# MLPs without a memset of their banks and with the first evictions ahead of splits, softplus ahead of splits, first loads in quarters

### What is the reference?

```python
def first_block(x, ...):
    for layer in range(DEPTH):
        h = rms_norm(x, norm_mix_pre[layer])
        ...
        x = x + rms_norm(m, norm_mix_post[layer])
        h = rms_norm(x, norm_mlp_pre[layer])
        x = x + rms_norm(sq_relu_mlp(h, mlp_w1[layer], mlp_w2[layer]), norm_mlp_post[layer])
    return x

def sq_relu_mlp(x, w1, w2):
    h = jax.nn.relu(x @ w1)
    return (h * h) @ w2

def stick_breaking(q, k, v, valid):
    ...
        z = jnp.einsum('bqhd,bshd->bhqs', qb, k).astype(jnp.float32) * dh ** -0.5
        ok = ((kpos[None, :] < qpos[:, None]) & valid[None, :])[None, None]
        log_1m = jnp.where(ok, -jax.nn.softplus(z), 0.0)
        after = lax.cumsum(log_1m, axis=3, reverse=True) - log_1m
        w = jnp.where(ok, jnp.exp(jax.nn.log_sigmoid(z) + after), 0.0)
        return jnp.einsum('bhqs,bshd->bqhd', w.astype(v.dtype), v)
    ...
```

### What does the change do?

The bank memset of each MLP is gone; instead the first matmul into each bank of the down products of step 0 starts the accumulation. At step 0 of an MLP VectorE takes the first pair of up tiles out of PSUM before it splits more weights. In the stick-breaking steps softplus stands before the split (VectorE), and the sigmoid after the rounding (ScalarE). The loads of x go in quarters, one of them on SyncE's queue; the gains go first and alone, the other parameters after x; the first chunk comes in two halves with a semaphore for the first, chunk 1 waits for one quarter of x, and identity and constants are loaded by SyncE after chunk 2. The copy of the meta tokens moves from the start into mixer_a.

```diff
--- before.py
+++ after.py
@@ -253,6 +253,8 @@
 
 
 N_PARAM = param_plan()
+
+N_GAINS = sum(n for at, n in PARAMS.values() if at < PARAMS["a_q_norm"][0])
 
 
 def pack_params(inputs):
@@ -450,7 +452,7 @@
 
 SEMAPHORES = (
     "chunk_arrived_0 chunk_arrived_1 chunk_arrived_2 "
-    "x_loaded_0 x_loaded_1 params_loaded identity_loaded constants_loaded constants_2_loaded "
+    "x_loaded_0 x_loaded_1 x_loaded_2 x_loaded_3 gains_loaded first_half_arrived params_loaded identity_loaded constants_loaded constants_2_loaded "
     "distance_written bias_loaded result_written "
     "half_done part_done weights_rounded weights_split act_evac dve_evac "
     "act_order dve_order constants_set "
@@ -460,7 +462,7 @@
     "inner_squared inner_summed inner_root inner_scaled inner_rounded inner_low "
     "unit_scored unit_biased unit_topped unit_exped unit_weighted unit_turned unit_copied unit_weighed "
     "y_ready y_rounded y_low y_low_pool "
-    "up_relued hidden_squared hidden_rounded hidden_split banks_zeroed "
+    "up_relued hidden_squared hidden_rounded hidden_split "
     "a_padded a_zeroed a_convolved a_conv_scaled a_k_roped a_k_spread_act a_k_spread_dve a_q_roped "
     "c_zeroed c_blocks c_gates_turned c_gelu_in c_gelu_out c_hid_out c_projected c_cmp_scored c_cmp_topped c_cmp_exped "
     "c_cmp_weighted c_cmp_turned c_cmp_copied "
@@ -688,16 +690,24 @@
     return banks[n], slice((m % 2) * SEQ, (m % 2 + 1) * SEQ) if m < KD - 2 else slice(0, SEQ)
 
 
-def sync_program(nc, t, s, weights, out_d, n_chunks):
+def sync_program(nc, t, s, weights, x_d, const_d, at_ident, out_d, n_chunks):
     sp = nc.sync
     arrived = (s.chunk_arrived_0, s.chunk_arrived_1, s.chunk_arrived_2)
+    sp.dma_start(t.xT[:, 2:4, X1], x_d[:, 2:4, :]).then_inc(s.x_loaded_1, 16)
     for c in range(n_chunks):
         if c == 1:
-            sp.wait_ge(s.x_loaded_0, 16)
-            sp.wait_ge(s.x_loaded_1, 16)
+            sp.wait_ge(s.x_loaded_2, 16)
         if c >= RING:
             sp.wait_ge(s.weights_split, 2 * (c - RING + 1))
+        if c == 0:
+            for half, sem in ((0, s.first_half_arrived), (1, arrived[0])):
+                part = slice(half * HALF * P, (half + 1) * HALF * P)
+                sp.dma_start(t.ring[:, 0, part], weights[0][:, part]).then_inc(sem, 16)
+            continue
         sp.dma_start(t.ring[:, c % RING, :], weights[c]).then_inc(arrived[c % RING], 16)
+        if c == RING - 1:
+            sp.dma_start(t.ident[:, :], const_d[:, at_ident:at_ident + P]).then_inc(s.identity_loaded, 16)
+            sp.dma_start(t.con[:, :], const_d[:, 0:at_ident]).then_inc(s.constants_loaded, 16)
     for n in range(2):
         sp.wait_ge(s.final_scaled, 2 * n + 2)
         sp.dma_start(out_d[:, 4 * n:4 * n + 4], t.sq[:, 4 * n:4 * n + 4, X1]).then_inc(s.result_written, 16)
@@ -716,7 +726,10 @@
         while self.n < min(halves, self.plan.halves):
             n, chunk = self.n, self.n // 2
             raw = t.ring[:, chunk % RING, (n % 2) * HALF * P:(n % 2 + 1) * HALF * P]
-            nc.scalar.wait_ge(arrived[chunk % RING], 16 * (chunk // RING + 1))
+            if n == 0:
+                nc.scalar.wait_ge(s.first_half_arrived, 16)
+            else:
+                nc.scalar.wait_ge(arrived[chunk % RING], 16 * (chunk // RING + 1))
             if n >= SPLITS:
                 nc.scalar.wait_ge(s.half_done, n - SPLITS + 1)
             nc.scalar.copy(t.w_high[:, n % SPLITS, :], raw).then_inc(s.weights_rounded, 1)
@@ -731,7 +744,7 @@
         self.upto(self.plan.consumed_by(self.plan.end[group] + n) + SPLITS)
 
 
-def scalar_program(nc, t, sig, x_d, params_d, const_d, const2_d):
+def scalar_program(nc, t, sig, x_d, params_d, const2_d):
     act, s = nc.scalar, sig.s
     bank = t.bank
     weights = WeightRounder(nc, t, s, sig.plan)
@@ -861,11 +874,11 @@
 
     def mixer_a():
         def ready(k):
-            act.wait_ge(s.x_loaded_0 if k < 4 else s.x_loaded_1, 16)
+            act.wait_ge((s.x_loaded_0, s.x_loaded_1, s.x_loaded_2, s.x_loaded_3)[k // 2], 16)
 
         def room(k):
             weights.upto(k + 2 if k < 4 else sig.plan.consumed_by(6 * (k - 3)) + SPLITS)
-        act.wait_ge(s.params_loaded, 16)
+        act.wait_ge(s.gains_loaded, 16)
         round_first("a", t.param("norm_mix_pre")[:, 0:8], X1, ready, room)
         weights.behind("a_cq")
         for i in range(3):
@@ -1196,14 +1209,14 @@
             if i < SB_H:
                 log1p(i)
             exp(i - 1)
-            if i % 2 == 0:
-                sigmoid(i // 2 - 1)
             n = i - 1
             if n % 2:
                 weights.behind(("e_gc", "e_gd")[n // 4], n % 4 // 2)
             else:
                 group = ("e_dv",) if n == 0 else (("e_gc", "e_gd")[(n - 1) // 4], (n - 1) % 4 // 2)
                 weights.beyond(group, HALF)
+            if i % 2 == 0:
+                sigmoid(i // 2 - 1)
             if i in (4, 6):
                 round_head(i - 4)
                 round_head(i - 3)
@@ -1224,12 +1237,11 @@
         for m in range(2, KD):
             act.activation(t.xT[:, m, X1], t.xT[:, m, X1], ACT.Copy, scale=gain[:, m:m + 1]).then_inc(s.final_gained, 1)
 
-    at_i = t.places["ident"][0]
-    act.dma_start(t.xT[:, 0:4, X1], x_d[:, 0:4, :]).then_inc(s.x_loaded_0, 16)
-    act.dma_start(t.xT[:, 4:8, X1], x_d[:, 4:8, :]).then_inc(s.x_loaded_1, 16)
-    act.dma_start(t.par[:, :], params_d).then_inc(s.params_loaded, 16)
-    act.dma_start(t.ident[:, :], const_d[:, at_i:at_i + P]).then_inc(s.identity_loaded, 16)
-    act.dma_start(t.con[:, :], const_d[:, 0:at_i]).then_inc(s.constants_loaded, 16)
+    act.dma_start(t.par[:, 0:N_GAINS], params_d[:, 0:N_GAINS]).then_inc(s.gains_loaded, 16)
+    act.dma_start(t.xT[:, 0:2, X1], x_d[:, 0:2, :]).then_inc(s.x_loaded_0, 16)
+    act.dma_start(t.xT[:, 4:6, X1], x_d[:, 4:6, :]).then_inc(s.x_loaded_2, 16)
+    act.dma_start(t.xT[:, 6:8, X1], x_d[:, 6:8, :]).then_inc(s.x_loaded_3, 16)
+    act.dma_start(t.par[:, N_GAINS:], params_d[:, N_GAINS:]).then_inc(s.params_loaded, 16)
     act.preload_act_table_set("natural_log_exp_and_others")
     act.wait_ge(s.constants_set, 3)
     mixer_a()
@@ -1368,17 +1380,19 @@
         first_lows(norm, gain_pre, X1, add_x)
         weights.beyond(last, FF_STEP * (KD // 2))
         pre_newton(norm, X1)
-        dve.memset(bank(3, 5), 0.0).then_inc(s.banks_zeroed, 1)
         rstd = t.mT[:, 0, X1][:, None, :].to_broadcast([P, 2, SEQ])
 
         def up(j):
             half = j % 2
             for pair in range(2):
-                weights.behind(*(("up", layer, 0) if j == 0 else ("up", layer, j, pair)))
+                if j > 0:
+                    weights.behind("up", layer, j, pair)
                 mine, n = slice(2 * pair, 2 * pair + 2), base + 2 * j + pair + 1
                 dve.wait_ge(*sig.product(*(("up", layer, 0) if j == 0 else ("up", layer, j, pair))))
                 dve.scalar_tensor_tensor(relu[:, half, mine, :], pairs(bank((2 * j + pair) % UP_BANKS)), 0.0, rstd, ALU.max,
                                          ALU.mult).then_inc(s.up_relued, 1)
+                if j == 0:
+                    weights.behind("up", layer, 0)
                 dve.wait_ge(s.hidden_rounded, n)
                 dve.tensor_tensor(low[:, half, mine, :], hidden[:, half, mine, :], high[:, half, mine, :].bitcast(F32),
                                   ALU.subtract).then_inc(s.hidden_split, 1)
@@ -1505,6 +1519,7 @@
         dve.wait_ge(s.a_k_roped, 1)
         dve.tensor_copy(t.a_kT[R, MLA_H // 2:MLA_H, :],
                         t.a_kr[R, None, :].to_broadcast([32, MLA_H // 2, SEQ])).then_inc(s.a_k_spread_dve, 1)
+        own.step(dve.tensor_copy(t.xT[:, :, 0:META], t.param("meta").rearrange("p (k n) -> p k n", k=KD)))
         dve.wait_ge(s.a_padded, 1)
         dve.wait_ge(*sig.emptied("a_gc", 1))
         cw = t.param("a_conv_w")
@@ -2135,14 +2150,14 @@
             if i < SB_H:
                 masked(i)
             added(i - 1)
+            if i < SB_H:
+                softplus(i)
             n = i - 1
             if n % 2:
                 weights.behind(("e_gc", "e_gd")[n // 4], n % 4 // 2)
             else:
                 group = ("e_dv",) if n == 0 else (("e_gc", "e_gd")[(n - 1) // 4], (n - 1) % 4 // 2)
                 weights.beyond(group, HALF)
-            if i < SB_H:
-                softplus(i)
             if i in (3, 5):
                 gated((i - 3) // 2)
                 gate_head(i - 3)
@@ -2178,8 +2193,6 @@
             dve.tensor_tensor(t.sq[:, k:k + 2, X1], t.xT[:, k:k + 2, X1], rstd[:, None, :].to_broadcast([P, 2, SEQ]),
                               ALU.mult).then_inc(s.final_scaled, 1)
 
-    dve.wait_ge(s.params_loaded, 16)
-    own.step(dve.tensor_copy(t.xT[:, :, 0:META], t.param("meta").rearrange("p (k n) -> p k n", k=KD)))
     mixer_a()
     mlp(0, t.param("norm_mlp_pre")[:, 0:8], t.param("norm_mlp_post")[:, 0:8], "a", ("out", 0, KD - 1))
     mixer_c()
@@ -2359,15 +2372,14 @@
         def down(j):
```

(9 more changed lines are left out.)

### What does the profiler show before the change?

How to read it: one execution, slowest core, us unless ns; L and a number is a source line. 1 busy time by engine, 2 the same in 40 slices (tenths; PEclk the granted TensorE clock), 3 DMA queues, 4 the chain that set the end, 5 groups by cost and what they waited for, 6 DMA issues and landing times.

```text
span 1165.1 us, 18952 instructions
## 1 busy us (share of the span) xinstructions
PE 1088.7 (93%) x7878; PEld 1007.3 (86%) x7878; DVE 720.8 (62%) x1332; ACT 533.7 (46%) x918; POOL 20.3 (2%) x28
## 2 busy tenths in 40 slices
PE   7999989999999889998999999899999899998886
PEld 7988889999998788878999999899878679797876
DVE  4688676555555848875665555677737735645543
ACT  4444545454443426554454444444325444235452
POOL 0000000000002000000000000000000010000000
PEclk8999999999999889999999999989989979899888
DMA  8443325555552331114365555233323224332201
GB/s 333 149 148 142 109 93 182 196 181 194 200 185 73 140 114 37 38 37 158 136 217 182 181 181 181 109 146 112 142 95 109 74 73 145 113 110 104 71 2 37
DMA packets 22900, 152.27 MB, mean 131 GB/s; under 512 B 2360, under 2 KB 4552, under 8 KB 5152
## 3 DMA queue, kind: packets, MB, share of 16 engines
q1 hardware_dynamic: 20784, 144.71, 34.8%
q10 hardware_dynamic: 1632, 4.64, 1.1%
q0 software_dynamic: 400, 1.72, 0.4%
HBM read 150.00 MB, written 1.07 MB: 130 GB/s over the span
## 4 chain that ended last, share of the span: by engine, by line
PE 80%; DVE 10%; ACT 6%; issue 3%; DMA 1%; ACTq 0%; DVEq 0%
PE psum L2226 70%; DVE weights_low L1255 3%; ACT weights_high L722 2%; PE psum L2390 2%; PE psum L2389 1%; PE psum L2546 1%; PE psum L2400 1%; DMA params<-params_dram 1%; PE psum L2692 1%; PE psum L2694 1%; PE psum L2720 0%; DVE c_k L1355 0%; DVE branch_out L1292 0%; ACT d_prob L1065 0%; PE psum L2581 0%
## 5 line engine op out<-in xcount | busy, mean ns | idle before, releaser
L1255 DVE TENSOR_TENSOR weights_low<-weight_ring,weights_high 128x1024 fp32r<-128x1024 f32 x273 | 330.9, 1224 | 220.7 <-ACT weights_high L722 219.5
L2226 PE MATMUL psum<-operand_high,weights_high 128*128 128x256 f32 (+1 forms) x1240 | 374.8, 302 | 29.7 <-DVE weights_low L1255 11.9
L722 ACT CAST weights_high<-weight_ring 128x1024 fp32r<-128x1024 f32 x273 | 282.5, 1045 | 238.3 <-PE psum L2226 217.1
L2226 PE MATMUL psum<-operand_high,weights_low 128*128 128x256 f32 (+1 forms) x1240 | 358.4, 289 | 0.0
L2226 PE MATMUL psum<-operand_low,weights_high 128*128 128x256 f32 (+1 forms) x1240 | 358.0, 289 | 0.0
L2226 PEld LDWEIGHTS psum<-operand_high,weights_high 128*128 128x128 f32 x1240 | 243.0, 196 | 35.9 <-issue 15.8
L2226 PEld LDWEIGHTS psum<-operand_low,weights_high 128*128 128x128 f32 x1240 | 242.3, 195 | 2.2
L2226 PEld LDWEIGHTS psum<-operand_high,weights_low 128*128 128x128 f32 x1240 | 242.1, 195 | 0.0
L2226 PE MATMUL psum<-hidden_high,weights_high 128*128 128x256 f32 x512 | 144.1, 281 | 0.0
L2226 PE MATMUL psum<-hidden_low,weights_high 128*128 128x256 f32 x512 | 143.2, 280 | 0.0
L2226 PE MATMUL psum<-hidden_high,weights_low 128*128 128x256 f32 x512 | 143.1, 279 | 0.0
(11 more groups left out here) (370 smaller groups left out, 1566.7 us busy)
## 6 DMA issues: line engine op xcount, KB each, us to landing
weight_ring<-weights_dram SPq DMA_DIRECT2D x137, 1024.0 KB, 4.8
constants<-constants_dram ACTq DMA_DIRECT2D x1, 2152.0 KB, 8.1
d_bias<-by_distance_dram POOLq DMA_DIRECT2D x1, 1664.0 KB, 7.5
residual<-x_t_dram ACTq DMA_DIRECT2D x2, 512.0 KB, 7.3
out_t<-squares SPq DMA_DIRECT2D x2, 512.0 KB, 3.0
constants<-constants_dram ACTq DMA_DIRECT2D x1, 945.0 KB, 9.4
params<-params_dram ACTq DMA_DIRECT2D x1, 347.0 KB, 8.2
identity<-constants_dram ACTq DMA_DIRECT2D x1, 64.0 KB, 7.8
```

Source lines behind the costliest of these rows:

```text
L722: nc.scalar.copy(t.w_high[:, n % SPLITS, :], raw).then_inc(s.weights_rounded, 1)
L1255: nc.vector.tensor_tensor(t.w_low[:, n % SPLITS, :], raw, t.w_high[:, n % SPLITS, :].bitcast(F32), ALU.subtract).then_inc(s.weights_split, 1)
L2226: return pe.matmul(out, lhs, rhs, start=start, stop=stop, skip_group_check=True)
```

### How long did it take before?

| what | value |
|---|---|
| time, median of 3 runs | 1165.54 us (1164.21 to 1165.93) |
| the profiled execution, its time and its span | 1166.48 us, 1165.1 us |
| TensorE busy | 1088.7 us (93%) |
| VectorE busy, ScalarE busy | 720.8 us (62%), 533.7 us (46%) |
| mean granted TensorE clock | 0.956 |
| rounding of a half chunk (ScalarE), splitting (VectorE), means | 1045 ns, 1224 ns |
| loads of x (two of 512 KB), parameters (347 KB), from issue to landing | 7.3 us, 8.2 us |

### What did the forecast say?

TensorE, busy 93% of the span, was taken to set the end. Gains of 4.5 + 4.8 + 5 + 4 = 18 us, less 1 for new waits, gave 1148.5 us, range 1142 to 1156.

### What happened to the run time?

The kernel now needs 1.3% less time.

The changed kernel took 1149.07 us (median of 4 runs, 1148.17 to 1149.43), the kernel before 1164.88 us (4 runs, 1161.86 to 1165.93). The ratio is 0.9865 with a 95% interval of 0.9849 to 0.9881: 15.8 us faster. Predicted were 1148.5 us, that is 17 us less than 1165.54 us.

What follows compares the result with a forecast made beforehand.

Steps and rivals of the forecast that it cites:

- The start: First product's wait for split weights: with small loads TensorE starts near 9.3 us instead of 13.8, 4.5 us won.
- The MLPs: First eviction in each MLP: memset gone and eviction first remove TensorE's wait of 2.4 us twice, 4.8 us won.
- Stick-breaking: TensorE's five waits for s_log, 5.8 us: softplus ahead of the split wins about 5 us, less a new wait or two.
- new waits: Taken off the summed gains: 1 us for new waits of TensorE.
- strongest way to the other side: Late sigmoid and splits stall eight stick-breaking steps 2.5 us each, start gives nothing: 1181 us; chance of slower 0.02.
- The clock: After the start's and first MLP's waits and in stick-breaking: shorter gaps return half of 2.4, 1.7 and 3.4 us, 4 us.

### Why was the prediction right?

The kernel is 15.8 us faster (1164.88 to 1149.07 us, ratio 0.9865, 0.9849 to 0.9881). The main cause is that TensorE, which sets the end, no longer waits at three kinds of places: behind softplus in stick-breaking (5.8 us), behind the memset ahead of the first eviction of the two MLPs (4.8 us), and for the first weights (2.7 us). These 13.3 us are gone from TensorE's waits and none came in their place; its whole idle time fell by 13.4 us. The profiled spans are 17.4 us apart because TensorE's busy time also fell by 4.0 us, at a higher granted clock. Most of the measured 15.8 us is thus idle time: at the same mean granted clock the change is worth 13.8 us (at 0.962) and 14.6 us (at 0.959), which leaves 1 to 2 us to the clock.

Each part put into the kernel before alone gave 2.7 us (first loads), 3.6 us (MLPs) and 9.3 us (stick-breaking) by the medians, together 15.6 us. The sum fits, but the intervals are wide (0.1 to 3.8, 3.1 to 6.8 and 6.3 to 12.5 us). TensorE's idle time in their profiles says the same without the clock: it fell by 1.2 us (the waits for softplus grew by 0.6 us in it), 6.0 and 6.7 us, together 13.9 us.

- The start was forecast to gain 4.5 us and gained 2.5. The step that failed is the sum behind the landing: to the landing of the first half chunk at about 7 us it added only its rounding (1.0 us) and its split (1.2 us), for a start near 9.3 us. In the changed kernel ScalarE first rounds two blocks of x (0.91 us) and squares them (0.52 us) in program order, and 3.87 us pass from the landing of x at 7.43 to the first product at 11.30. The profile before had the same steps, 3.85 us from the landing of the parameters at 9.94 to the first product at 13.79, so the gain could be read there as that of the landing alone, 2.5 us. The landing itself came out right partly by luck. It was worked out as 1.6 MB at 265 GB/s; in the run that rounds the first half chunk ahead of x that half has landed at 7.0 us, but with 207 GB/s between 1.0 and 7.0 us, which is 1.2 MB. With the weights rounded ahead of x the first product still came only at 10.75 us, since the low parts of x then stand ahead of the split on VectorE. The Trainium skill says in "PSUM — Partial Sum Buffer", section "Engine vs sequencer instructions", that the queues of ScalarE and VectorE are strict first in, first out; the trace agrees, the rounding at 8.96 us sits behind work on x, though in the run that rounds the weights first their data was there at 7.0 us.
- The MLPs were forecast to gain 4.8 us of waits, and these waits, 2.4 us twice, are gone. Right in size, and the reason can now be cut finer: with only the memset gone (ratio 0.9949, 0.9925 to 0.9972) the kernel is as fast as with the eviction moved as well (0.9957, 0.9942 to 0.9973). The 2.19 us of memset in front of the eviction were enough to make it late. Moving the eviction ahead of two splits adds nothing that these runs can see.
- Stick-breaking was forecast to gain about 5 us, less 1 for new waits. It gained all 5.8 us of the waits for softplus, with no new wait: TensorE's idle time from the first softplus to the output projection fell from 11.7 to 6.1 us in the changed kernel, and to 5.4 us with this part alone. That part alone measured 9.3 us by the medians, but 7.8 us at the same mean clock. Softplus ahead of the split does most of it. With the sigmoid put back ahead of the rounding, 1.5 us of waits for softplus and 1.4 us for the exponentials return and TensorE's idle time there is 3.0 us longer than in the changed kernel, because VectorE stands 2.7 us before the split instead of 0.8 and the next head's mask waits behind it. The "strongest way to the other side", a sigmoid that comes too late in its new place and a first half chunk that two queues delay, did not happen.
- The clock was forecast to give back 4 us through shorter gaps: half of the 7.5 us that slow stretches cost at the start, behind the first MLP's wait and in stick-breaking. TensorE's busy time did fall by 4.0 us between the two profiles, but that match is luck, and the reason given is shown at none of the three places. At the start nothing came back: 0.50 over 4.7 us before costs 2.4 us, and 0.50 over 2.7 us and 0.74 over the next 4.0 us after cost 2.4 us too (estimates: each length times what its clock lacks to 1.00), since a wait of 4.4 us is left. At the first MLP 0.79 became 1.00; but with the first loads changed alone, where TensorE waits the same 2.4 us, the clock is 1.00 there as well. In stick-breaking the busy time fell by 1.0 us (53.56 to 52.56). The granted clock of that stretch is 0.93, 0.92, 0.88 and 0.93 in four kernels with the old order and 0.94, 0.98, 0.97 and 0.98 in four with softplus moved; one profile each, which suggests that the waits pull it down but does not settle it. And clocks moved where nothing was edited: 0.79 to 1.00 in the first mixer's attention, 1.00 to 0.84 behind the second MLP.

So the mechanism that carries the result, waits of TensorE that an earlier place in the program takes away, was right. That the time came within 0.6 us of the forecast is partly luck: the start was 2 us too much, stick-breaking nearly 2 us too little, the clock's 4 us at least 2 too much, and the kernel before measured 0.7 us less than the forecast started from.

### What carries over to other kernels?

On an engine that works in program order, look at what stands between a ready input and the one instruction that the bottleneck engine waits for. Bulk work for later (here the splits of weights that are wanted only halves ahead) goes behind that instruction, and a memset that a flag of the first matmul can replace goes away; where the work behind it feeds the same loop, its order on the other engine counts as well. When a load is made to land earlier, add up everything that the engines do in order after the landing, not only the two steps that name the data; the chain of the profile before shows them. When a change is worth about 1%, compare runs of the same granted clock, and take busy and idle time apart before either is credited to the change.

### What did the runs show of the hardware that had not been expected?

The same kernel takes different times with the clock that it is granted. Of 19 runs of the kernel before, the six at a mean granted clock of 0.956 took 1166.16 to 1166.72 us, and five at 0.962 took 1161.05 to 1162.43 us: about 4.5 us, more than a quarter of what the change brings and more than its first two parts bring each. The MLP part alone spread from 1154.6 (0.962) to 1161.87 us (0.956). The four runs of the changed kernel lay between 0.959 and 0.962. The gain of a part is therefore known only to its interval, and waits in the traces are the firmer evidence. Nor does one and the same wait always have the same effect: behind TensorE's 2.4 us at the first MLP the granted clock over 8 us was 0.79 in the kernel before, 0.87 with the stick-breaking part alone and 1.00 with the first loads alone; behind the same wait at the second MLP it was 1.00 in all three. The Trainium skill, "TensorE: Matmul & The Clock Gate", section "What's actually happening", says that the number of matmuls which the same kernel runs at the slow clock in its first microseconds varies from run to run, with the state of the clock gate when the kernel starts. The spread here is of that kind, but over the whole kernel, and these runs do not show what sets it.

A memset of five PSUM banks (128x2560 in single precision) took 2.19 us on VectorE, about as long as two weight splits (2.24 us). Starting the accumulation with the first matmul into each bank instead cost nothing that shows: the matmuls number 7878 either way, and with this edit alone no wait of TensorE grew by more than 0.1 us.
